# MLP weights W2 of a hybrid decoder block: cast on the way into SBUF in the first tile, instead of inside DRAM during attention

## The diff under test

The DMAs from DRAM to DRAM in attention are gone. In the first MLP tile GpSimd issues 16 DMAs that cast a block of `w_ff2` straight into its ring buffer: the first five after the 23rd `square_relu` of the tile, the other eleven after the last, each when the matmuls of five units earlier are done and the block there has been stored. SyncE stores each block from its buffer to `w2s` once it has arrived. Tiles 1 to 7 load from `w2s` as before, where the first loads also wait for the stores. SyncE's loads of W1 for the next tile stand behind these stores in its order.

```diff
+    def w2_arrived(eng, n):
+        eng.wait_ge((W2c_in if n < 16 else W2_in)[n % NW2], W2_N[n])
...
         def issue_w2(T, u):
             n = T * 16 + u
             h, g = units2[u]
-            if n < 16:
-                sp.wait_ge(w2s_out[u], 16)
-            if n >= NW2:
-                sp.wait_ge(ff2_mm, (n - NW2 + 1) * 4)
+            if n < 32:
+                sp.wait_ge(w2s_out[u % NW2], 16 * (u // NW2 + 1))
+                if u < NW2:
+                    sp.wait_ge(w2s_out[(n - NW2) % NW2], 16 * ((n - NW2) // NW2 + 1))
+            sp.wait_ge(ff2_mm, (n - NW2 + 1) * 4)
             sp.dma_start(out=W2b[n % NW2][:], in_=w2s[h, g]).then_inc(W2_in[n % NW2], 16)
+
+        def store_w2(u):
+            h, g = units2[u]
+            w2_arrived(sp, u)
+            sp.dma_start(out=w2s[h, g], in_=W2b[u % NW2][:]).then_inc(w2s_out[u % NW2], 16)
...
-        for u in range(NW2):
-            issue_w2(0, u)
...
             for u in range(NW2, 16):
-                issue_w2(T, u)
+                if T == 0:
+                    if u == NW2:
+                        for u0 in range(NW2):
+                            store_w2(u0)
+                    store_w2(u)
+                else:
+                    issue_w2(T, u)
                 if T < 7 and u < 9:
                     issue_w1(T + 1, u - NW2)
...
-        def cast_w2(i):
-            h, g = units2[i]
-            gp.dma_start(out=w2s[h, g], in_=w_ff2[h, g]).then_inc(w2s_out[i], 16)
+        def load_w2(u):
+            h, g = units2[u]
+            if u < NW2:
+                if u == 0:
+                    gp.wait_ge(attn_done, 96)
+            else:
+                gp.wait_ge(ff2_mm, (u - NW2 + 1) * 4)
+                gp.wait_ge(w2s_out[u % NW2], 16 * (u // NW2))
+            gp.dma_start(out=W2b[u % NW2][:], in_=w_ff2[h, g]).then_inc(W2c_in[u % NW2], 16)
...
-            if P < 8:
-                for i in range(2 * P, 2 * P + 2):
-                    gp.wait_ge(bias_done, P * 24 + 12 + 4 * (i % 2))
-                    cast_w2(i)
...
+                if T == 0 and f == NF + 14:
+                    for u in range(NW2):
+                        load_w2(u)
+            if T == 0:
+                for u in range(NW2, 16):
+                    load_w2(u)
...
-            pe.wait_ge(W2_in[n % NW2], 16 * (n // NW2 + 1))
+            w2_arrived(pe, n)
```

More of the change, by code:

```diff
@@ L270, in build_program @@
     w1s_out = [sem("w1s_out%d" % i) for i in range(8)]
-    w2s_out = [sem("w2s_out%d" % i) for i in range(16)]
+    w2s_out = [sem("w2s_out%d" % i) for i in range(NW2)]
     ks_out = [sem("ks_out%d" % i) for i in range(2)]
@@ L287, in build_program @@
     W2_in = [sem("W2_in%d" % i) for i in range(NW2)]
+    W2c_in = [sem("W2c_in%d" % i) for i in range(NW2)]
     ff1_mm, relu_done, aT_done, ff2_mm, h2_done = sem("ff1_mm"), sem("relu_done"), sem("aT_done"), sem("ff2_mm"), sem("h2_done")
@@ L464, in build_program @@
     W1_N = {n: 16 * len([m for m in range(n + 1) if w1_buf(m) == w1_buf(n)]) for n in range(64)}
+    W2_N = {n: 16 * len([m for m in range(0 if n < 16 else 16, n + 1) if m % NW2 == n % NW2]) for n in range(128)}
+    def w2_arrived(eng, n):
+        eng.wait_ge((W2c_in if n < 16 else W2_in)[n % NW2], W2_N[n])
     def f1_bank(f):
```

## What the kernel has to compute

```python
def reference(x, ...):                       # x: (4, 8192, 1024) f32, one layer
    hn = rms_norm(h, norm1_g)                # h = x
    proj = hn @ w_in                         # q, k, v of 12 heads, u and z of 4 gMLP groups
    attn = mixture_of_dilations(q, k, v, slopes)   # windows/dilations (128,1) (512,4) (2048,16), ALiBi
    gmlp = chunked_spatial_gating(u, z, ...)       # causal in chunks of 128
    mixed = concatenate([rms_norm(attn, attn_out_g), rms_norm(gmlp, gmlp_out_g)])
    h = h + mixed @ w_out
    hn = rms_norm(h, norm2_g)
    h = h + square(relu(hn @ w_ff1)) @ w_ff2       # w_ff1 1024x4096, w_ff2 4096x1024
    return rms_norm(h, final_norm_g)
```

## The kernel as it stood

| | before |
|---|---|
| timed, median (2 runs) | 2021.67 us |
| timed, lowest and highest | 1934.42 and 2108.92 us |
| the profiled execution's own time | 1861.95 us |
| its span, slowest core (of 1822.9 to 1860.9) | 1860.9 us |
| PE busy | 1712.0 us, 92% |
| DVE busy | 849.3 us, 46% |
| ACT busy | 771.4 us, 41% |
| POOL busy | 601.4 us, 32% |
| granted TensorE clock, slowest core | 0.974 |

### Profiler output for the unedited kernel

The page is one execution under the profiler, slowest core; times in us unless marked ns, Lnnn a source line. Parts: engine busy times, 40 slices in busy tenths (PEclk is TensorE's granted clock), DMA queues, the critical chain, the costliest instruction groups (busy, mean ns, idle before and its releaser), DMA issues.

```text
span 1860.9 us, 33158 instructions; the slowest of 8 cores (1822.9 to 1860.9 us)
## 1 busy us (share of the span) xinstructions
PE 1712.0 (92%) x11460; PEld 890.1 (48%) x11460; DVE 849.3 (46%) x1122; ACT 771.4 (41%) x1361; POOL 601.4 (32%) x509
## 2 busy tenths in 40 slices
PE   3988898998999888869999999999999999999997
PEld 1544454565555555435444444444444444444443
DVE  3655554499998899784414124023032141230102
ACT  3745464577777777533213224123032131231311
POOL 2122132125344455344314324234133142341330
PEclk9998999999999999979999999999999999999999
DMA  9897995668978977645367455653753574546343
GB/s 217 196 170 157 189 216 115 189 168 205 236 197 199 243 202 216 191 130 158 108 211 216 131 184 182 204 169 103 238 167 129 180 237 142 181 153 204 126 135 113
DMA packets 145617, 330.70 MB, mean 178 GB/s; under 512 B 72672, under 2 KB 90528, under 8 KB 134064
## 3 DMA queue, kind: packets, MB, share of 16 engines
q1 hardware_dynamic: 135984, 283.54, 48.8%
q0 software_dynamic: 9472, 45.03, 14.6%
HBM read 314.55 MB, written 62.59 MB: 203 GB/s over the span
## 4 chain that ended last, share of the span: by engine, by line
PE 72%; DMA 13%; issue 4%; DVE 4%; POOL 3%; ACT 2%; SPq 2%; ACTq 0%; DVEq 0%; POOLq 0%
PE ps L1091 24%; PE ps L1015 23%; PE ps L995 5%; PE ps L934 4%; PE ps L1058 4%; PE ps L976 4%; DMA vs<-vst 3%; POOL att L783 3%; DMA rec<-recs 2%; PE ps L925 2%; PE ps L1039 2%; DMA xt<-x_own 2%; DMA dn<-acc 1%; DMA recs<-rdn 1%; PE ps L909 1%
## 5 line engine op out<-in xcount | busy, mean ns | idle before, releaser
L1091 PE MATMUL ps<-W2b,aT 128*128 128x512 bf16 x2048 | 443.3, 379 | 0.0
L1015 PE MATMUL ps<-hn2T,W1b 128*128 128x512 bf16 x1984 | 441.1, 380 | 0.0
L804 POOL TENSOR_TENSOR aT<-rl 128x512 bf16<-128x512 f32 x256 | 275.2, 1085 | 470.7 <-ACT rl L1262 470.5
L1226 ACT ACTIVATE P<-ps 128x1024 bf16<-128x1024 f32 x288 | 279.2, 1021 | 132.8 <-PE ps L1039 132.4
L1091 PEld LDWEIGHTS ps<-W2b,aT 128*128 128x128 bf16 x2048 | 200.4, 98 | 241.6
L1015 PEld LDWEIGHTS ps<-hn2T,W1b 128*128 128x128 bf16 x1984 | 193.7, 98 | 232.1 <-issue 2.4
L1496 DVE TENSOR_TENSOR h<-h,ps 128x512 f32<-128x512 f32 x64 | 44.0, 688 | 509.8 <-PE ps L1091 509.8
L1262 ACT ACTIVATE rl<-ps 128x512 f32<-128x512 f32 x256 | 151.5, 597 | 284.8 <-PE ps L1015 242.4
L1451 DVE TENSOR_TENSOR P<-P,wt 128x1024 bf16<-128x1024 bf16 x288 | 250.0, 882 | 40.0 <-ACT P L1226 33.4
L1058 PE MATMUL ps<-P,vaug 128*128 128x128 bf16 (+1 forms) x1920 | 180.5, 234 | 40.1 <-DVE acc L1478 21.5
L976 PE MATMUL ps<-hnT,wqk 128*128 128x512 bf16 x768 | 214.1, 386 | 0.0
(11 more groups left out here) (96 smaller groups left out, 1382.0 us busy)
## 6 DMA issues: line engine op xcount, KB each, us to landing
W2b<-w2s SPq DMA_DIRECT2D x128, 512.0 KB, 8.3
W1b<-w1s SPq DMA_DIRECT2D x62, 1024.0 KB, 9.3
vaug<-vs SPq DMA_DIRECT2D x12, 1536.0 KB, 9.9
xt<-x_own SPq DMA_DIRECT2D x32, 512.0 KB, 8.8
h<-x_res SPq DMA_DIRECT2D x32, 512.0 KB, 9.5
out<-ot SPq DMA_DIRECT2D x32, 512.0 KB, 4.5
vs<-vst SPq DMA_DIRECT2D x48, 288.0 KB, 6.9
rec<-recs POOLq DMA_DIRECT2D x24, 512.0 KB, 7.3
```

The lines of the kernel that those rows point to most:

```text
L804: gp.tensor_tensor(out=aT[:, f, :], in0=rl[n % 2][:], in1=rl[n % 2][:], op=ALU.mult).then_inc(aT_done, 1)
L1015: m = pe.matmul(ps[:, bk, :], lhsT=W1b[w1_buf(n)][:, c, cc * 128:(cc + 1) * 128], rhs=hn2T[T % 2][:, c, :], start=c == 0, stop=c == 7)
L1091: m = pe.matmul(ps[:, blk, :], lhsT=aT[:, f, blk * 128:(blk + 1) * 128], rhs=W2b[n % NW2][:, cc, :], start=g == 0 and cc == 0, stop=g == 7 ...
L1226: act.activation(out=P2[U % 4][:], in_=ps[:, sA:sA + 2, :], func=AF.Exp).then_inc(exp_done, 1)
```

## Timing with the edit

Run time went up by 0.84%.

The changed kernel takes 1874.23 us (median of 21 runs, lowest 1868.11); the kernel before takes 1860.68 us (median of 20, lowest 1847.54). The ratio is 1.0084, with a 95% interval of 1.006 to 1.0108: slower by 0.8%. The 2021.67 us of the first table is the median of two disturbed runs of the kernel before, and the profiled execution's 1861.95 us is near the median of its 20. The profiled execution of the changed kernel took 1868.79 us, its slowest core 1867.7.

A forecast was written before the change was run, and what follows sets the result against it. The prediction took DMA transfers in the first tile's W2 products to outlast their matmuls. From 1862 us it took 6 for attention, added 17 for the stall and 5 for the clock: 1878 us, range 1848 to 1925.

The forecast's parts named there:

- the clock: Whole kernel: clock lost after TensorE's stalls adds 5 us to the sum.
- likeliest case: Total time: within 2% of the kernel before, chance 0.75.
- The starting point: Total time: the sum starts from the profiled execution's own 1861.95 us.
- the gain in attention: Attention passes without casts: 3 us from the long pass and 3 us from the other seven, 6 us saved.
- The stall in tile 0: First tile's W2 products: 73 us of transfers for 56 us of matmuls, so TensorE stalls for 17 us.
- The second derivation of the stall: W2 ring, first tile: a 16.2 us load against four units, 14 us, is 2 us late a turn; stores may add.
- SyncE's order: First tile: SyncE's W1 loads, held behind the stores, should still be early enough; tiles 1 to 7 as before.
- The faster case: Attention: GpSimd's small transfers hold the passes; without casts each of eight shortens by 3 us, the ring keeps up, 1840 us.

## Review

### Why the prediction was right or wrong

**The main cause.** The change made the kernel slower (ratio 1.0084) because in the first MLP tile, tile 0, it asks the 16 DMA engines for more than they have. From the first W2 matmul of tile 0 to the first of tile 1 the kernel before takes 126.9 us on every core, the changed one 149.6 in the mean. On the slowest core the W2 products, 56 us of matmuls, stretch to 76.16 us at a DMA share of 0.96, which is 73 us of transfers; in the kernel before it was 34. The share on that core is 1.00 to 1.05 in every ten microseconds in which TensorE stalls. With four W1 loads on the same engines cut to an eighth each, and W2's own transfers untouched, 9.4 of the 22.7 us came back. Attention, from the first to the eleventh of GpSimd's fetches of sums, went from 390.9 to 382.5 us and so returns 8.4.

**The total: close, with terms that made up for one another.** The prediction took 6 us off for attention, added 17 for a stall and 5 for the clock, and came to 1878 us, 16 above its start and 0.9% slower. Measured were -8.4, +16.1 and +6.6 us inside the traces, and 1874.23 us and 0.8% in the total. Its likeliest case, within 2%, came true, and the time lies in its range of 1848 to 1925.

**The starting point: borne out, but not argued.** The sum starts at the 1862 us of the profiled execution, and why the timed median of 2021.67 us in the table of times before is left aside was not said. Against that median 1878 us would be a gain of 7%, where the kernel came out slower. The median of 20 runs of the kernel before is 1860.68 us, so the start held.

**The step that failed: the gain in attention.** The prediction named the right sign. But it expected 6 us, 3 of them from one long pass with a late table load and less than half a microsecond from each other pass. In the mean of the eight cores that pass went from 39.7 to 39.1 us, so it gave back 0.6 us and not 3. On the slowest cores it took 41.9 us both before and after, with VectorE waiting for the table load 3.82 us before and 2.84 us after: the load is late without a cast beside it. The other passes gave 7.8 us and not 3. The five ahead of the long one went from 37.5, 38.3, 39.4, 38.7 and 38.7 us to 37.3, 37.3, 38.1, 36.8 and 37.4, and the one behind it, without casts in both kernels, from 38.6 to 37.4. The failed step was to take the price of a cast from one core, with that pass without casts as the measure. In the total of the slowest core the removal alone is worth about 5 us (ratio 0.9971, interval 0.9934 to 1.0007), so that the 6 in the sum did no harm is luck.

**The stall in tile 0: right in kind and size.** The prediction counted 73 us of transfers for 56 us of matmuls and took the difference, 17 us, as the stall. Measured were 73 us of transfers on the slowest core, and in the mean of the cores 16.1 us of waits for blocks of W2 and 6.6 us beside them, for which it had 5. The latter belong mostly to matmuls after a stop: in one stretch of ten microseconds the granted clock was 0.66 in the mean, between the two levels of 1.2 and 2.4 GHz, and on the slowest core the tile's W2 matmuls were busy 60.8 us instead of 56. The price of a block read from f32, 3.2 us of all engines, was measured as 3.0 to 3.2; from bf16 1.7 and 1.6.

**The second derivation of the stall: wrong.** The prediction also got the 17 us from the ring of five buffers: a load that takes 16.2 us to land is 2 us late against four units of matmuls, and the store adds to each turn. Two measurements speak against it. With the stores taken from other bytes and the buffers not held, the waits for W2 fell from 16.1 to 10.4 us, but others came in their place and tile 0 still took 147.8 us. And the f32 load into SBUF landed after 11.0 us in the median, inside the 14 us of four units; the 16.2 us were those of a cast from DRAM to DRAM under attention's load, another transfer. That the two derivations agreed was chance.

**SyncE's order: right.** The W1 loads that stand behind the stores landed late (24.9 us in the median around the stretch, against 10.7 before) and still in time: TensorE waited 0.0 us for W1, and from the first W2 matmul of tile 1 on both kernels take 813.1 us.

**The faster case: the gain exists and is small, and its mechanism is not borne out.** It held that GpSimd's round of small transfers bounds the passes of attention and that each would shorten by 3 us without casts. With casts that move 16 KB in the place of 512, at the same place with the same waits, attention took 383.0 us, against 390.8 to 393.0 with full casts. So it is indeed the casts' transfers and not GpSimd's time, and they are worth 1 us a pass. GpSimd's round does get shorter with them: it waited 107 us of attention for the reciprocals that it writes and reads back with full casts and 96 with tiny ones, in the mean of the cores. But the round does not seem to set the length of a pass. Without any cast GpSimd had 41 us to spare waiting for VectorE's sums, where it had 20 with full and 21 with tiny casts, and attention took 382.5 us, about as with tiny ones. VectorE is busy 350 us of attention in the kernel before and in the changed one, and its idle time fell from 40 to 32 us, in several small waits: for the fetched sums from 5.7 to 2.9, for ScalarE 26.2 to 24.3, for the table loads 1.7 to 0.7. Why these are shorter beside fewer transfers was not tested.

**What the sum hid.** The two additions are not additive. f32 loads without stores cost 7.4 us, stores with bf16 loads 5.5, both 22.7. Each alone leaves the engines under capacity over the whole stretch (47.6 us of 60 with the f32 loads, 49.1 of 60 with the stores), and stalls only where the prefetches of W1 and `mixT` pile up. The kernel before has the same pile, 20 us at a share of 1.01 and 1.02, and gets through it without a stop. With both additions there is no slack ahead of or behind the pile; that this is the whole reason is read from the windows and was not tested by itself. My later expectation that the f32 loads alone would cost 0 to 3 us missed, it seems for that reason: it compared totals, and a ring of five buffers can't use the free time ahead.

The Trainium skill, page "DMA: Bandwidth & Descriptors", section "Issuing engines are not separate DMA queues", says that DMAs started by the scalar, sync or gpsimd engine all run on the same 16 DMA engines and interleave. The traces agree: in 100 us around the stretch GpSimd's queue took 50.8% of the engines and SyncE's 42.0%, and cutting transfers on SyncE's queue shortened by 9.4 us a stretch whose waits are for loads issued by GpSimd.

### What to carry to other kernels

Before moving a transfer from a busy stage into a quiet one, add up the time of all DMA engines there, at the price per block that the queue totals give (a casting load costs nearly two plain ones), and do it in windows of ten microseconds, since what counts is the full stretch, not the mean share. Where that sum passes the matmuls' time, freeing buffers may only move the stall to another consumer, as it did here (1.8 us of 22.7 came back); taking bytes out brought 9.4 us back. A term worth a microsecond per repetition is read as a mean over all cores and repetitions, not from one pair on one core.

### What the runs showed of the hardware that was not expected

A load of 0.52 MB of bf16 costs the 16 engines 1.6 us, and the same block read from f32 with a cast 3.0 to 3.2 us. The price thus goes nearly with the bytes read. The profile counts the bytes that land: 16 blocks read from f32 stand in it as 8.39 MB, like 16 from bf16. So the changed kernel's full stretch shows only 204 to 312 GB/s while the engines show a share of 1.0, and a full stretch without f32 loads shows 345 and 365. The GB/s column did not show that the engines were full, and the share did. Two windows of the kernel with stores and bf16 loads, core 0 (the last two numbers are DMA share and GB/s):

```profile
939.00:949.00 10.00, 10.00 (x48) 4.56 (x47) 2.75 (x4) 2.90 (x8) 1.06 (x2) 1.00 1.01 345
949.00:959.00 10.00, 10.00 (x48) 4.46 (x46) 0.00 (x0) 0.00 (x0) 1.06 (x2) 1.00 0.99 365
```

What was not tried: a longer ring, loads of f32 issued before the stretch, and stores put off to tile 1.
